# Waiting for the gather two back instead of four back, ahead of the wait for the free home

**Profiler page.** One profiled execution on the slowest core, in us unless ns is written; L12 is line 12 of the kernel. 1 busy time (PEld: TensorE's weight loads), 2 busy tenths in 40 slices (PEclk: granted clock), 3 DMA queues, 4 the chain that ended last, 5 costly groups with the idle time before them and its releaser, 6 DMA issues.

```text
span 193.1 us, 2157 instructions; the slowest of 8 cores (190.4 to 193.1 us)
## 1 busy us (share of the span) xinstructions
PE 100.0 (52%) x844; PEld 52.9 (27%) x844; DVE 88.3 (46%) x215; ACT 39.4 (20%) x72; POOL 48.3 (25%) x43
## 2 busy tenths in 40 slices
PE   0049989999997655344227001674034430443852
PEld 0037977874443322112003000121001110111521
DVE  1027797200126500983340889884443535343451
ACT  0154927213232311041005012100000000000031
POOL 1000270400000000287330003533534434347000
PEclk9999999999999999975555555555555555555885
DMA  5999999999999999999999999999999999999940
GB/s 143 260 299 341 322 339 346 329 328 365 326 338 350 339 345 343 322 374 322 317 321 338 334 345 321 329 348 339 343 355 336 346 345 334 343 341 331 268 168 27
DMA packets 9090, 61.11 MB, mean 317 GB/s; under 512 B 1012, under 2 KB 1140, under 8 KB 2168
## 3 DMA queue, kind: packets, MB, share of 16 engines
q0 software_dynamic: 4896, 33.56, 51.2%
q1 hardware_dynamic: 3320, 21.12, 32.7%
q10 hardware_dynamic: 864, 6.31, 10.1%
HBM read 60.85 MB, written 0.13 MB: 316 GB/s over the span
## 4 chain that ended last, share of the span: by engine, by line
DMA 63%; PE 18%; POOL 7%; issue 5%; ACT 3%; DVE 2%; POOLq 1%; another core or an unknown queue 1%; ACTq 0%; DVEq 0%
DMA ring<-in_experts,expert 37%; DMA ring<-in_stream 20%; DMA ring<-in_experts,late_rows 5%; POOL ring L335 5%; PE psum L702 4%; PE psum L783 2%; PE psum L763 2%; PE psum L764 2%; PE psum L765 2%; POOL lo L272 1%; POOL ring L345 1%; ACT hi L370 1%; POOLq L76 1%; ACT squares_keys L379 1%; DVE ring L653 1%
## 5 line engine op out<-in xcount | busy, mean ns | idle before, releaser
L702 PE MATMUL psum<-ring,spread 128*32 128x256 f32 x256 | 30.2, 617 | 59.9 <-DVE spread L660 57.7
L335 POOL DMA_INDIRECT ring<-in_experts,expert x30 | 35.6, 1187 | 96.8 <-PE psum L702 55.7
L653 DVE SCALAR_TENSOR_TENSOR ring<-ring,x_wide 128x1024 f32<-128x1024 f32 x32 | 39.0, 1227 | 36.6 <-DMA ring<-in_experts,expert 35.2
L702 PEld LDWEIGHTS psum<-ring,spread 128*32 128x32 f32 x256 | 9.2, 153 | 79.8 <-DVE spread L660 73.2
L450 ACT ACTIVATE gelu<-dots,stats 128x2 f32<-128x2 f32 (+1 forms) x17 | 5.0, 295 | 79.6 <-DVE ring L653 79.6
L702 PE MATMUL psum<-ring,ffn_T 128*32 128x256 f32 x128 | 10.1, 432 | 11.5 <-DMA ring<-in_stream 11.0
L272 POOL TENSOR_TENSOR lo<-ring,hi 128x1024 fp32r<-128x1024 f32 x3 | 7.2, 2398 | 29.8 <-ACT hi L370 29.8
L717 PE MATMUL psum<-h_T,ring 128*128 128x256 f32 x16 | 5.5, 516 | 12.4 <-DVE h_T L495 12.4
L370 ACT ACTIVATE hi<-ring 128x1024 fp32r<-128x1024 f32 x7 | 7.3, 1053 | 4.4 <-DMA ring<-in_stream 2.5
L522 DVE TENSOR_REDUCE stats<-psum 128x2 f32<-128x512 f32 x1 | 0.7, 692 | 16.2 <-PE psum L804 16.2
L702 PEld LDWEIGHTS psum<-ring,ffn_T 128*32 128x32 f32 x128 | 3.5, 117 | 17.0 <-DMA ring<-in_stream 14.7
(11 more groups left out here) (163 smaller groups left out, 148.3 us busy)
## 6 DMA issues: line engine op xcount, KB each, us to landing
ring<-in_stream SPq DMA_DIRECT2D x18, 1024.0 KB, 21.3
ring<-in_stream ACTq DMA_DIRECT2D x5, 1024.0 KB, 32.0
x_cols<-in_all_T ACTq DMA_DIRECT2D x1, 1038.0 KB, 11.1
squares_keys<-in_keys SPq DMA_DIRECT2D x2, 512.0 KB, 14.1
ring<-in_stream SPq DMA_DIRECT2D x2, 512.0 KB, 19.9
ring<-in_experts,expert POOLq DMA_INDIRECT x30, 11.8
out_x<-x_att SPq DMA_DIRECT2D x1, 128.0 KB, 1.7
ring<-in_experts,late_rows POOLq DMA_INDIRECT x4, 11.4
```

The source lines that it names most:

```text
L335: pool.indirect_dma_start(ring[:, 2 * home(g):2 * home(g) + 2, :].rearrange("p a d -> p (a d)"), None, experts, bass.IndirectOffsetOnAxis( ...
L653: dve.scalar_tensor_tensor(down_of(g), down_of(g), 1.0, x_wide[:, :, :].rearrange("p c n -> p (c n)"), ALU.mult, ALU.mult, accum_out=dots[ ...
L702: done = pe.matmul(target[c * OWN:(c + 1) * OWN, :], left, rows[:, c * QUARTER:(c + 1) * QUARTER], start=start, stop=stop)
```

**Starting point.**

| what | value |
| --- | --- |
| median of 3 runs | 195.28 us (194.82 to 195.34) |
| span of the profiled execution, slowest core | 193.1 us |
| spans of the eight cores | 190.4 to 193.1 us |
| busy PE, DVE, ACT, POOL | 100.0, 88.3, 39.4, 48.3 us |
| share of the chain of waits on DMA | 63% |
| bytes moved by one core | 61.11 MB, mean 317 GB/s |
| gathers at L335 | 30, median 11.8 us from issue to landing |

**Computes.**

```python
def peer_ffn(x, w_query, sub_keys1, sub_keys2, expert_down, expert_up):
    ...
        top_s, pos = lax.top_k(cand, PEER_TOPK)
        eidx = jnp.take_along_axis(cidx, pos, axis=-1)
        g = jax.nn.softmax(top_s, axis=-1).astype(xc.dtype)
        u = expert_down[eidx]
        act = jax.nn.gelu(jnp.einsum("chkd,cd->chk", u, xc), approximate=False)
        vv = expert_up[eidx]
        return jnp.einsum("chk,chkd->cd", g * act, vv)
```

**Modification.** From gather 20 on, GpSimd waits for the landing of the gather two back (four back stays from 12 to 19). The wait stands ahead of that for the free home, for all gathers from 12 on and for the late pair. The late pair's waits move from gathers 26 and 27 to gathers 28 and 29.

```diff
 DEPTH, DEPTH_FROM = 4, 12
+CLOSE, CLOSE_FROM = 2, 20
...
+                if g >= DEPTH_FROM:
+                    wait_down(pool, g - (CLOSE if g >= CLOSE_FROM else DEPTH))
                 wait_home(g)
-                if g >= DEPTH_FROM:
-                    wait_down(pool, g - DEPTH)
                 pool.indirect_dma_start(
...
             for i in range(LATE):
+                wait_down(pool, GATHERS - LATE - CLOSE)
                 wait_home(GATHERS - LATE + i)
-                wait_down(pool, GATHERS - LATE - DEPTH)
                 pool.indirect_dma_start(
...
-            wait_down(pool, GATHERS - LATE - DEPTH + 1)
+            wait_down(pool, GATHERS - LATE - CLOSE + 1)
             for i in range(LATE):
```

**After the run.** Slower: a run takes 5.5% more time than it did.

| | before | with the change |
| --- | --- | --- |
| median, us | 195.31 (6 runs) | 205.46 (6 runs) |
| lowest to highest | 194.67 to 195.75 | 204.71 to 207.35 |
| ratio, 95% interval | | 1.055, 1.0513 to 1.0587 |
| profiled span, slowest core | 193.1 | 204.0 |
| spans of the cores | 190.4 to 193.1 | 200.1 to 204.0 |

What follows compares the result with a forecast made beforehand. The prediction took the DMA queue to bound the kernel, with engines busy 1.00 at 346 GB/s. Twelve steps of about 0.33 us, 4 us with nothing given back, on 195.31 us led to its 199.0 us, range 195.1 to 203.0.

Steps and rivals of the forecast that it cites:

- the landing bounds the loop, not the free home: At GpSimd's waits: the landing releases GpSimd, so the wait's place costs nothing and only its distance counts.
- The round trip of 6.8 us: Per gather, two in flight: 0.72 + 1.3 + 1.1 + 3.06 + 0.6 us, 0.7 us too long for 6.11 us.
- The 1.1 us until data flows: From GpSimd's end to a gather's first data: about 1.1 us, estimated from the first load.
- Each gather then takes about 0.33 us more: Gathers 20 to 29 and the late pair's two waits: 12 steps of about 0.33 us, 4 us on the path.
- The late pair: The late pair's two waits, at distance two: two of the 12 steps, about 0.33 us more each.
- Nothing given back: Whole kernel: no time is regained, as the bytes are the same.
- The other side: Last 45 us: less interference between eight cores, 1.5% more bandwidth, end near 194.5 us; chance of over 0.3% faster 0.14.

**Why the prediction was wrong: two gathers in flight lengthen each other's round trip.**

A gather here is one load of 1.05 MB by row numbers, issued by GpSimd. Its landing is its completion, and its round trip runs from the landing that lets GpSimd start it to its own landing. "Two in flight" means that GpSimd waits for the landing two back before it issues the next one. The prediction had the direction and the place. It said that the DMA queue sets the pace, that the order of the waits costs nothing, and that two gathers in flight don't cover a round trip. It gave 199.0 us, 195.1 to 203.0, and 205.46 was measured.

**The main cause of the outcome** is the distance of two: from gather 20 on the DMA queue no longer keeps its engines busy. They were busy for 0.84 of the time at 263 GB/s where the kernel before had 0.99 and 341 GB/s, and a gather takes 4.08 us instead of 3.06 on the slowest core. Ten gathers make 10.2 us of it. The runs isolate it. With the changed order alone and four in flight the kernel took 194.75 us against 194.45 before, with three in flight 194.63. With two in flight only from gather 26 on it was 199.57. With one it was 239.47.

**That the landing bounds the loop, not the free home: right.** Before the change GpSimd went on 0.72 to 0.76 us after a landing, also at gathers where the profile names PE, which frees the homes, as the releaser; and the new order alone measured a ratio of 1.0009.

**The round trip of 6.8 us: about right as a sum for a gather alone, in part by luck.** With one in flight the gathers took 6.6 to 6.9 us each, landing to landing. Inside the sum the transfer was too short (3.06 us for 3.4) and the time from the last bytes to the landing too long (0.6 us for 0.34). The 1.1 us until data flows was the average of the slowest core; the other cores had 0.7. The Trainium skill, page "DMA: Bandwidth & Descriptors", section "Anatomy of one DMA — SWDGE (gpsimd) path", gives 2.0 us plus the bytes at 436 GB/s for a DMA issued by GpSimd, an estimate of 4.4 us for 1.05 MB. The trace is above that estimate: on the slowest core the ten lone gathers landed 6.2 to 7.5 us after the start of GpSimd's part, 6.6 on average, and even from the end of that part it was 4.36 to 5.69 us, 4.85 on average. The measurement decides here.

**"Each gather then takes about 0.33 us more": this step failed.** It shared the lone round trip's surplus, 6.8 less 2 x 3.06 us, between two gathers and took their round trips to interleave without touching. Measured were 1.02 us more per gather; with two in flight the round trip was 2 x 4.08 = 8.2 us on the slowest core and 7.6 to 7.9 on the other seven. The terms of the lone round trip are not what failed: its measured 6.9 us would give 0.39 us by the same rule. The windows between the landings of gathers 19 and 29 (busy share 0.84, and 0.99 before) split the 1.02 us. Engines idle: 4.08 x 0.16 = 0.65 us per gather against 0.03 before, 0.62 more. Engines busy, but on slower transfers: 4.08 x 0.84 = 3.43 us against 3.03, 0.40 more. The sum had 0.33 of idle time and no slower transfers.

Three things in the trace of the changed kernel show how that happens. The windows of its entry, in half microseconds; the last two columns are the busy share of the 16 DMA engines and GB/s:

```profile
148.50:149.00 0.50, 0.00 (x0) 0.00 (x0) 0.01 (x1) 0.00 (x0) 0.50 (x1) 0.50 0.08 33
149.00:149.50 0.50, 0.00 (x0) 0.00 (x0) 0.00 (x0) 0.00 (x0) 0.31 (x1) 0.50 0.04 16
149.50:150.00 0.50, 0.00 (x0) 0.00 (x0) 0.00 (x0) 0.00 (x0) 0.00 (x0) 0.50 0.04 16
150.00:150.50 0.50, 0.00 (x0) 0.00 (x0) 0.30 (x1) 0.00 (x0) 0.07 (x1) 0.50 0.74 147
150.50:151.00 0.50, 0.00 (x0) 0.00 (x0) 0.50 (x1) 0.00 (x0) 0.50 (x1) 0.50 0.83 213
151.00:151.50 0.50, 0.00 (x0) 0.00 (x0) 0.43 (x2) 0.04 (x1) 0.50 (x1) 0.50 1.05 295
...
152.50:153.00 0.50, 0.50 (x12) 0.27 (x8) 0.00 (x0) 0.00 (x0) 0.00 (x0) 0.50 0.95 328
```

First, the engines don't finish together. From 148.5 to 150.0 us a share of 0.04 to 0.08 of 16 engines is about one engine still at work on gather 19, which lands at 150.20; it ends 1.2 us behind the next slowest. The others have nothing to do. In the kernel before, with four in flight, they were busy for 0.98 of the time from 145 to 150 us. So large a lag is not the rule: over gathers 20 to 29 the last engine ended 0.25 us behind the next slowest on average.

Second, a gather that meets idle engines starts slowly: 147 and 213 GB/s at shares of 0.74 and 0.83, where the full queue moved 346 at 1.00. Its first sixteen packets of 8 KB took 0.64 us each, as the average over the ten gathers, and 0.39 us before the change. That is 0.25 of the 0.40 us of slower transfers. Lone gathers have the same slow start, 0.60 us per packet on the slowest core.

Third, data starts late although a gather is issued. GpSimd had done its part of gather 22 at 156.94 us, and then the engines emptied:

```profile
157.50:158.00 0.50, 0.00 (x0) 0.00 (x0) 0.00 (x0) 0.00 (x0) 0.00 (x0) 0.50 0.39 148
158.00:158.50 0.50, 0.00 (x0) 0.00 (x0) 0.00 (x0) 0.00 (x0) 0.00 (x0) 0.50 0.08 33
158.50:159.00 0.50, 0.00 (x0) 0.00 (x0) 0.26 (x1) 0.00 (x0) 0.03 (x1) 0.50 0.34 82
```

The first packet of gather 22 came at 158.81, 1.87 us after GpSimd's end and just behind the landing of gather 21 at 158.74. By the packet records, all but 0.04 us of the idle time per gather fell where a gather that GpSimd was done with still had packets to start, and about half of it ahead of that gather's first packet. GpSimd's own part is therefore not what the engines waited for in most of it. From GpSimd's end to the first packet passed 1.3 us on average with two in flight and 1.1 with one on the slowest cores, and 1.0 to 1.3 against 0.7 on the others.

How the 1.02 us divides among the uneven end, the slow start and the late start was not isolated by a run. Nor was it shown why the data starts later beside a second gather, or why the packets behind the first sixteen took 0.39 us with two in flight and 0.33 with one. That the surplus over the lone round trip comes from the two gathers' meeting is read from these traces; its cause stays open.

**The late pair: about right.** The last two gathers wait for the landing two back too. Two steps of 0.33 us were predicted, 0.65 us in all; the time from the landing of gather 29 to the last landing rose by 0.50 us.

**Nothing given back: right.** The stretch from the last landing to the end was 5.5 us in both. **The other side** of the prediction, more bandwidth by less interference between the cores, did not show in any run: three in flight brought a ratio of 1.002 (0.9997 to 1.0042). A small slip besides: 12 steps of 0.33 us on 195.3 us give 199.3 us, not 199.0.

**What to carry to other kernels.**

Where a queue of gathers sets the pace, keep enough in flight that the number in flight times the steady time of one transfer clears the lone round trip with room to spare. Here 3 x 3.06 = 9.2 us was enough for a lone round trip of 6.9 us; with 2 x 3.06 = 6.1 us the loss per gather was two and a half times the 0.39 us that the plain difference says, and three times the 0.33 us that was predicted. A transfer time that was read from a full queue can't be used for one that runs dry, and here even the measured lone round trip did not give the loss: measure at the depth that is meant, and expect a loss beyond the sum as soon as the engines idle. And a shorter time from issue to landing (7.4 us instead of 11.5) is no gain when it only means a shorter queue.

**What the runs showed of the hardware that was not expected.**

A gather of 1.05 MB that starts on idle DMA engines is slow at first. Gather 28 of the kernel with one in flight moved 211 GB/s over its first sixteen packets of 8 KB and 382 GB/s over the other 112, at a busy share of 0.98 in both. The 382 is faster than the 341 to 346 GB/s that the full queue moved while all eight cores kept theirs full. Whether the pauses of the other cores are what lets a lone gather run faster was not tested. From GpSimd's end to the first packet of a lone gather passed 0.7 us in most cases and up to 1.9 us, from the end of its last packet to the landing 0.34 us. One of sixteen engines can be 1.2 us behind the others at the end of a gather; what such a lag costs with four or three in flight does not show in the times.
